# Output stage of a hybrid decoder layer: VectorE's normalisations placed between halves of scans and back rotations

**Profile.** One profiled execution on the slowest core, in us unless ns is written; L12 is line 12 of the kernel. 1 busy time (PEld: TensorE's weight loads), 2 busy tenths in 40 slices (PEclk: granted clock), 3 DMA queues, 4 the chain that ended last, 5 costly groups with the idle time before them and its releaser, 6 DMA issues.

```text
span 1087.8 us, 18176 instructions; the slowest of 8 cores (1078.3 to 1087.8 us)
## 1 busy us (share of the span) xinstructions
PE 954.0 (88%) x5954; PEld 491.6 (45%) x6056; DVE 792.4 (73%) x1006; ACT 667.5 (61%) x979; POOL 330.6 (30%) x327
## 2 busy tenths in 40 slices
PE   1576679899999899899999899898999899998996
PEld 1554334453545345443555344443545344543543
DVE  3867739739985689639975699649965799559947
ACT  3743276657656765757656675767556766667444
POOL 2670103511253014411253115411353116401450
PEclk9687789899999999999999999999999999999998
DMA  7871510317704381318604480418413570328423
GB/s 205 224 163 59 78 23 1 102 54 170 179 1 156 78 186 47 117 39 186 162 17 139 88 203 22 136 26 208 136 57 100 119 191 1 98 39 210 123 94 155
DMA packets 34907, 119.50 MB, mean 110 GB/s; under 512 B 4160, under 2 KB 5888, under 8 KB 34816
## 3 DMA queue, kind: packets, MB, share of 16 engines
q1 hardware_dynamic: 21712, 76.85, 20.8%
q0 software_dynamic: 10800, 33.10, 18.3%
q10 hardware_dynamic: 2304, 8.39, 3.0%
HBM read 88.50 MB, written 33.55 MB: 112 GB/s over the span
## 4 chain that ended last, share of the span: by engine, by line
DVE 38%; PE 34%; issue 15%; ACT 6%; DMA 4%; POOL 1%; DVEq 1%; ACTq 0%; SPq 0%; POOLq 0%
PE ps_all L1319 9%; DVE SA L845 7%; PE ps_all L1298 7%; PE ps_all L1312 5%; DVE late L845 4%; DVE late L789 4%; PE ps_all L1490 4%; DVE late L686 3%; DVE late L803 3%; PE ps_all L1511 3%; DVE late L818 3%; DVE late L804 2%; PE ps_all L1287 2%; DVE yaT L834 2%; DMA xn<-x 2%
## 5 line engine op out<-in xcount | busy, mean ns | idle before, releaser
L1319 PE MATMUL ps_all<-hT,wi 128*128 128x512 bf16 x1608 | 369.5, 381 | 17.9 <-DVE late L818 6.9
L1319 PEld LDWEIGHTS ps_all<-hT,wi 128*128 128x128 bf16 x1664 | 159.0, 98 | 201.0 <-issue 22.6
L1490 PE MATMUL ps_all<-late,Gt 128*128 128x512 bf16 x868 | 208.8, 383 | 18.3 <-DVE late L818 13.8
L1118 POOL DMA_DIRECT2D late<-x x56 | 47.9, 855 | 339.9 <-DVE late L818 337.2
L1490 PEld LDWEIGHTS ps_all<-late,Gt 128*128 128x128 bf16 x896 | 81.4, 98 | 124.5 <-issue 39.2
L732 DVE TENSOR_SCALAR hb<-xn,st_in 128x1024 bf16<-128x1024 f32 x72 | 74.3, 1036 | 65.5 <-POOL st_in L1106 63.8
L818 DVE SCALAR_TENSOR_TENSOR late<-ps_all,st_out,gpost 128x1024 f32<-128x1024 f32 x64 | 82.1, 1283 | 46.6 <-ACT st_out L463 43.4
L1298 PE MATMUL ps_all<-wi,hT 128*128 128x384 bf16 x512 | 96.3, 334 | 6.4 <-DVE Um L737 3.3
L438 ACT ACTIVATE PT<-ps_all 128x1024 bf16<-128x1024 f32 x64 | 65.4, 1022 | 52.2 <-PE ps_all L1427 52.1
L845 DVE TENSOR_TENSOR_SCAN SA<-Up 96x1040 f32<-96x1040 bf16 (+1 forms) x32 | 93.1, 2910 | 0.5
L407 ACT ACTIVATE hT<-ps_all 128x1024 bf16<-128x1024 bf16 x64 | 65.4, 1022 | 44.3 <-PE ps_all L1287 43.6
(11 more groups left out here) (150 smaller groups left out, 1503.0 us busy)
## 6 DMA issues: line engine op xcount, KB each, us to landing
xn<-x SPq DMA_DIRECT2D x67, 512.0 KB, 4.4
late<-x POOLq DMA_DIRECT2D x56, 512.0 KB, 5.8
out<-late SPq DMA_DIRECT2D x56, 512.0 KB, 3.7
Gt<-w_in ACTq DMA_DIRECT2D x16, 512.0 KB, 6.5
xn<-mem SPq DMA_DIRECT2D x8, 512.0 KB, 4.8
late<-w_out POOLq DMA_DIRECT2D x8, 256.0 KB, 10.8
hT<-x SPq DMA_DIRECT2D x4, 512.0 KB, 6.9
out<-hT SPq DMA_DIRECT2D x4, 512.0 KB, 2.6
```

What stands on the lines that cost most here:

```text
L1319: ins = e.matmul(bank.v([[1, 512]], off=512 * h), lhsT=wi.v([[1, 128]], off=dc * 2048 + col), rhs=hT.v([[1, 512]], off=dc * 1024 + 512 * h ...
L1490: ins = e.matmul(bank.v([[1, 512]], off=512 * h), lhsT=Gt.v([[1, 128]], off=c * 1024 + j * 128), rhs=wo.v([[1, 512]], off=c * 1024 + 512 * ...
```

**Timings so far.**

| what | value |
|---|---|
| time, median of 3 runs | 1103.05 us (1086.68 to 1123.5) |
| the profiled execution's own time | 1089.5 us |
| its span on the slowest core | 1087.8 us (cores 1078.3 to 1087.8) |
| TensorE matmuls busy | 954.0 us, 88% |
| VectorE busy | 792.4 us, 73% |
| ScalarE busy | 667.5 us, 61% |
| GpSimd busy | 330.6 us, 30% |
| chain that ended last, by engine | DVE 38%, PE 34%, issue 15%, ACT 6%, DMA 4% |

**Reference program.**

```python
def reference(x, mem, ...):                       # x: (32, 2048, 1024) float32
    h = rmsnorm(x, g_pre)
    proj = h @ w_in                               # 1024 x 2048
    val, gate = proj[..., :1024], proj[..., 1024:]
    u_pool, u_ssm, q = val[..., :384], val[..., 384:768], val[..., 768:]
    y_pool = pool_mixer(u_pool, w_pool, pool_scale)          # causal windows of 2, 4, 8, 16
    y_ssm = s5_mixer(u_ssm, ...)                             # complex diagonal scan, gelu, GLU
    y_att = memory_attention(q, mem, g_mem, w_kv)            # 4 heads, 256 memory tokens
    y = concatenate([y_pool, y_ssm, y_att]) * silu(gate)
    out = y @ w_out                               # 1024 x 1024
    return x + rmsnorm(out, g_post)
```

**Modification.** The two scans of a chunk and the two halves of a back rotation become separate calls, and VectorE's order in the output stage is changed. The first chunk's first scan stands ahead of the first normalisation; the first chunk's second back rotation goes behind the third normalisation; the second chunk's scans are split by a normalisation and a scaling, and both its back rotations move to the end of the stage. In the third unit (u == 2) TensorE does the second half of block 5 ahead of the values, and ScalarE squares block 5 ahead of the inverse of the denominators. ScalarE's `decay_rows(n, 1)` moves from behind unit 1 into unit 2, and `decay_rows(n, 2)` behind two pooling copies. The operations themselves are the same.

```diff
# ScalarE
                     out_square(n - 1, 2 * u)
-                    den_inverse(n, u)
-                    out_square(n - 1, 2 * u + 1)
-                    if u == 1:
+                    if u == 2:
                         decay_rows(n, 1)
-                decay_rows(n, 2)
+                        out_square(n - 1, 5)
+                        den_inverse(n, u)
+                    else:
+                        den_inverse(n, u)
+                        out_square(n - 1, 2 * u + 1)
                 y_gelu(n, 0)
...
                 pool_copy(n, 0)
                 pool_copy(n, 1)
+                decay_rows(n, 2)
                 yg_copy(n, 0)
# VectorE: one scan, one half of a back rotation
+            def state_scan(n, c, part):
+                if part == 0:
+                    e.wait_ge(rin.sem, rin.at(n, c, 5))
+                    e.wait_ge(car_in.sem, car_in.at(n, c, 1))
+                    e.wait_ge(decay.sem, decay.at(n, c))
+                g = T1.v([[1, 516]], off=516 * part)
+                e.tensor_tensor_scan(out=g, data0=T3.v(), data1=g, initial=0.0, op0=ALU.mult,
+                                     op1=ALU.add).then_inc(scan.sem, 1)
...
+            def rotate_back(n, c, part):
...
+                if part == 0:
+                    e.wait_ge(scan.sem, scan.at(n, c, 1))
...
+                else:
+                    e.wait_ge(rout.sem, rout.at(n, c, 3))
+                p, q_, op = (sn, cs, ALU.add) if part else (cs, sn, ALU.subtract)
+                e.tensor_tensor(out=T2.v(), in0=gr, in1=p, op=ALU.mult).then_inc(rout.sem, 1)
+                e.tensor_tensor(out=T3.v(), in0=gi, in1=q_, op=ALU.mult).then_inc(rout.sem, 1)
...
# VectorE: the order in the stage
                 rotate_in(n, 0)
+                state_scan(n, 0, 0)
                 out_norm(n - 1, 0)
-                scans(n, 0)
+                state_scan(n, 0, 1)
+                att_scale(n, 0)
                 out_norm(n - 1, 1)
-                att_scale(n, 0)
-                rotate_out(n, 0)
+                rotate_back(n, 0, 0)
                 out_norm(n - 1, 2)
                 att_scale(n, 1)
+                rotate_back(n, 0, 1)
                 out_norm(n - 1, 3)
                 carry_in(n, 1)
                 rotate_in(n, 1)
                 out_norm(n - 1, 4)
-                scans(n, 1)
+                state_scan(n, 1, 0)
                 out_norm(n - 1, 5)
                 att_scale(n, 2)
-                rotate_out(n, 1)
+                state_scan(n, 1, 1)
                 out_norm(n - 1, 6)
                 att_scale(n, 3)
+                rotate_back(n, 1, 0)
                 out_norm(n - 1, 7)
+                rotate_back(n, 1, 1)
                 carry_in(n, 2)
                 rotate_in(n, 2)
# TensorE
                     out_half(n - 1, 2 * u + 1, 0)
-                    values(n, u)
-                    out_half(n - 1, 2 * u + 1, 1)
+                    if u == 2:
+                        out_half(n - 1, 5, 1)
+                        values(n, u)
+                    else:
+                        values(n, u)
+                        out_half(n - 1, 2 * u + 1, 1)
```

More of the change, by code:

```diff
@@ L781, in rotate_in @@
                 e.tensor_tensor(out=im, in0=a, in1=im, op=ALU.subtract).then_inc(rin.sem, 1)
-            def scans(n, c):
[L784 to L792, removed]
+            def state_scan(n, c, part):
[6 more added lines that the diff above has]
+                                     op1=ALU.add).then_inc(scan.sem, 1)
+            def scans(n, c):
+                state_scan(n, c, 0)
+                state_scan(n, c, 1)
+            def rotate_back(n, c, part):
                 gr, gi = T1.v([[1, 516]]), T1.v([[1, 516]], off=516)
@@ L796, in rotate_out @@
                 one = [[129, 4], [1, 1]]
[L797 to L809, removed]
+                if part == 0:
+                    e.wait_ge(scan.sem, scan.at(n, c, 1))
+                    if c == 2:
+                        e.wait_ge(ymm.sem, ymm.at(n, 0))
+                else:
[3 more added lines that the diff above has]
+                e.tensor_tensor(out=T3.v(), in0=gi, in1=q_, op=ALU.mult).then_inc(rout.sem, 1)
+                e.wait_ge(rout.sem, rout.at(n, c, 4 * part + 1))
+                e.tensor_tensor(out=Hs[c % 2].v([[128, 4], [1, 128]], off=512 * part), in0=T2.v(g), in1=T3.v(g),
+                                op=op).then_inc(rout.sem, 1)
+                e.tensor_tensor(out=Hc.v([[1, 4], [1, 1]], off=12 * part + 4 * c), in0=T2.v(one, off=128),
+                                in1=T3.v(one, off=128), op=op).then_inc(rout.sem, 1)
+            def rotate_out(n, c):
+                rotate_back(n, c, 0)
+                rotate_back(n, c, 1)
             def out_norm(n, j):
```

**After the run.** Change in run time: +1.1%.

| what | before | after |
|---|---|---|
| time, median | 1096.70 us (1086.68 to 1123.50, 4 runs) | 1100.82 us (1100.37 to 1101.31, 4 runs) |
| ratio after / before | | 1.0111, 95% interval 1.0091 to 1.0131 |
| the profiled execution's own time | 1089.5 us | 1100.85 us |
| its span on the slowest core | 1087.8 us | 1099.2 us |
| VectorE busy | 792.4 us | 789.8 us |

The kernel became 1.1% slower, about 12 us.

What follows compares the result with a forecast made beforehand. The prediction took VectorE to end each tile: 4.4 us of moved rotation less a 2.9 us lead delays the third input rotation by 1.5 us. Seven tiles make about 11 us, so 1089.5 us becomes 1100 us, range 1078 to 1120 us.

Steps and rivals of the forecast that it cites:

- plus 11 us: Whole kernel: the third input rotation starting 1.5 us later in each of seven tiles, added to the profiled 1089.5 us.
- VectorE, not TensorE, ends the tile: Tile's end: TensorE waited 32.5 us in all for the next scaled input, which VectorE makes after the third rotation.
- The stage's end, 2.9 us becoming 7.3 us: Start of last attention scaling to third input rotation: 2.9 us before, 7.3 us with 4.4 us of back rotation between.
- TensorE and ScalarE bring the last scaling forward by 2.9 us: Output stage: the last attention scaling comes 2.9 us earlier, 3.4 us less about 0.5 us of new stalls.
- 3.4 us for TensorE: Third normalisation in the output stage: TensorE's 1.97 us wait and 1.46 us of slow products go, per tile at most.
- the 0.5 us allowed for them: Output stage: estimate of TensorE's new stalls at the fifth and sixth normalisations, about 0.5 us a tile.
- the forecast 1.5 us: Third input rotation of each tile: starts 4.4 - 2.9 = 1.5 us later.
- The way to the other side: TensorE's lead lasts to the tile's end, back rotations hidden in other waits: 1066 us; faster by over 2% had 0.13.
- the 24 us: Whole kernel, other side: 3.4 us off each of seven tiles, taking 1089.5 us to 1066 us.

**Why the prediction met the time and missed two terms of its sum.**

**The main cause.** The change is 1.1% slower because it puts both halves of the second back rotation, 4.4 us of VectorE's work a tile, between the last attention scaling and the third input rotation, where they fill no idle time, and because its normalisations wait for the stores that free their three buffers. Moving that rotation alone in the kernel before cost 1.45% (1105.77 us), with 0.2 us of waits for stores on the slowest core. In the changed kernel, putting it back alone gave 1098.76 us, a fourth buffer alone 1094.82 us, both together 1082.06 us, against 1100.82 us. So with four buffers the rotation's place is worth 12.8 us, and with the rotation put back the fourth buffer is worth 16.7 us; with the other cause in place each is worth only 2.1 us, which the noise could hide, or 6.0 us. They mask each other, since either leaves VectorE late at the same point: the third input rotation of a tile came 43.5 us after the first before the change and 46.4 us after it, 45.7 us with the rotation alone put back, 45.6 us with the fourth buffer alone, and 42.8 us with both.

**The time and the direction.** The prediction was 1100 us, reached as 1089.5 us of the profiled execution plus 11 us. The profiled execution after took 1100.85 us, 11.4 us more. But beside the first median of before, 1103.05 us, the forecast of 1100 us reads as 0.3% faster: the sum meant a slowdown of 1%, and the forecast did not put it as a ratio. The measured ratio is 1.0111. The total was met partly by luck, as the terms below show.

**"VectorE, not TensorE, ends the tile": right.** The first rotations of the second and the eighth tile lay 961.0 - 236.8 = 724.2 us apart before and 973.1 - 236.6 = 736.5 us after, on each slowest core. That is 2.05 us more in each of six tiles, although TensorE had lost its longest wait of the stage. Its waits for three results that hang on the end of VectorE's tile rose from 36.4 to 45.7 us.

**The stage's end, 2.9 us becoming 7.3 us: right.** It measured 2.87 and 7.31 us in the tiles that were read, and 3.0 and 7.6 us as the mean of seven. The profile had all that was needed: the order of the calls and the length of one half.

**"TensorE and ScalarE bring the last scaling forward by 2.9 us": this step failed.** It came forward by 1.8 us (from 40.6 to 38.8 us after the tile's first input rotation, mean of seven tiles), and by 2.3 us, to 38.3 us, with a fourth buffer and so without waits for stores. Even that was not TensorE's and ScalarE's doing alone. With four buffers and the second back rotation in its old place the scaling came at 39.9 us: what the rest of the change brings forward is 0.6 us, and the other 1.6 us come from taking the rotation out of the scaling's way.

The term behind it, 3.4 us for TensorE, was read from one tile. In all seven tiles TensorE waited 1.97 us for the third normalisation, but the eight products after it took 3.35 and 3.50 us in only two tiles and 1.89 us in the other five. The tile that was read is one of the two. One of the five, and the other of the two:

```profile
257.02 1.89 PE L1490 MATMUL ps_all<-late,Gt 128*128 128x512 bf16 x8 [1.97 <-DVE late L818]
...
378.99 3.50 PE L1490 MATMUL ps_all<-late,Gt 128*128 128x512 bf16 x8 [1.96 <-DVE late L818]
```

The mean gain was 1.97 + 2 / 7 x 1.5 = 2.4 us, and the new waits at the sixth and seventh blocks, 0.41 + 0.73 us, took back more than twice the 0.5 us allowed for them. That leaves 1.3 us for TensorE, of which 0.6 us reached the scaling; where the rest went stays open. With 4.4 us of rotation against 1.8 us of lead, the third rotation should have come 2.6 us later, not 1.5 us. With the fourth buffer in the changed kernel it came 45.6 us after the first rotation against 43.5 us before: 2.1 us later, which is 4.4 - 2.3.

**The stores were not foreseen: a term put at nothing.** The sum had no term for the three buffers that the normalisations write. 21.9 us of waits came up, which put the third rotation another 0.8 us a tile later (46.4 against 45.6 us); the fourth buffer, which removes them, gave 6.0 us.

**Why the total still agreed: luck.** The third rotation came 2.8 us later, nearly twice the forecast 1.5 us, but the end of the window sums only 2.4 us and the next tile 2.05 us. And the last tile, which has no next one to feed, was 0.8 us shorter. Two errors in one direction were met by savings behind the third rotation that the sum did not count.

**The way to the other side** was that TensorE's lead lasts to the tile's end, 1066 us. With the rotation put back and the buffer added, what is left of the change took 1082.06 us, ratio 0.9942: it gains something, but of the 24 us only 5 to 6 us (0.42% against the kernel before with four buffers, 0.58% against the kernel before itself).

**The clock.** The granted clock around TensorE's wait before, in stretches of 4 us (columns: length; busy time and count of TensorE, its weight loads, VectorE, ScalarE, GpSimd; granted clock; DMA share; GB/s):

```profile
618.00:622.00 4.00, 2.03 (x9) 0.74 (x8) 3.83 (x7) 3.47 (x8) 0.43 (x1) 0.93 0.88 295
622.00:626.00 4.00, 3.84 (x26) 1.58 (x26) 2.21 (x5) 0.26 (x1) 1.26 (x2) 0.64 0.72 115
```

TensorE was busy 2.03 of 4 us around its wait, and the next stretch has a mean granted clock of 0.64, a mix of the two levels of 1.2 and 2.4 GHz (0.50 and 1.00). The Trainium skill, page "TensorE: Matmul & The Clock Gate", Part 1, says that the clock has these two levels, the lower one when TensorE has been idle; the trace agrees on the levels. That the same 1.97 us was followed by eight products in 1.89 us in five tiles and in 3.35 to 3.50 us in two shows that the length of one wait does not settle it here.

After the change the lower level no longer came in this stage. It came at the end of five tiles, behind TensorE's longer waits there, as in these rows of the changed kernel around its wait for Vv, which VectorE casts behind its second window sum:

```profile
559.00:563.00 4.00, 0.59 (x10) 0.52 (x12) 4.00 (x6) 2.85 (x4) 2.72 (x2) 1.00 0.01 2
563.00:567.00 4.00, 3.78 (x25) 1.73 (x26) 3.97 (x2) 3.68 (x6) 1.31 (x1) 0.57 0.00 0
```

Before, it came there in three tiles (all on the slowest core). So part of what a late VectorE costs may reach the time by way of the clock; no run parts the two.

**The slower transfers.** From issue to landing a store took 3.7 us before and 5.7 us after, and a residual's addition 5.8 and 6.3 us; the DMA engines were 72% and 88% busy in the two stretches of before above. With four buffers a store took 4.2 us in the kernel before and 5.9 us in the changed one, so the longer time goes with the change and not with the number of buffers. The Trainium skill, page "DMA: Bandwidth & Descriptors", section "Issuing engines are not separate DMA queues", says that transfers started by different engines run on the same 16 DMA engines and interleave. That would let additions and stores slow each other when the normalisations are spaced more evenly. The landing times fit it, but no run here varied the spacing alone, so the reason for the longer transfers stays open.

**What to carry to other kernels.**

Before moving work behind a wait, ask what fills the hole that it leaves: here a rotation that hid about 3 us of waiting for ScalarE was put where it hid nothing. When a reordering makes one engine release a resource earlier, check the next resource round the same loop, here the buffers and the two DMAs behind each of them. If undoing one suspected cause changes little, undo it together with its rival before dropping it, since two causes that end at the same point mask each other; and take a term from all repetitions of a stage, not from one.

**What the runs showed that was not expected.**

- The same 1.97 us wait of TensorE in seven equal tiles cost 1.5 us of slow products in two of them and none in five.
- Three buffers sufficed before (1.0 us of waits on the slowest core) and not after (21.9 us), although the same 56 additions and stores of 512 KB ran; the median store took 3.7 us before and 5.7 us after.
- Without waits for stores the tiles became alike: the time from a tile's first to its third input rotation spread over 0.6 us with the rotation put back and four buffers (42.42 to 43.05 us), and over 4.3 us with the rotation put back and three (43.5 to 47.8 us).
